# Token choice by a four-way search, and fewer waits between the choice and the experts

### Which function is being tuned?

```python
L, D, N_EXPERTS, cap = 2048, 1024, 16, 256   # d_ff of an expert: 2048

def expert_choice_moe(h, w_router, w_gate, w_up, w_down):
    aff = softmax(einsum('bld,de->ble', h, w_router), axis=-1)
    gates, idx = top_k(swapaxes(aff, 1, 2), cap)      # each expert takes its 256 best tokens
    xs = h[idx]                                       # per batch
    a = silu(einsum('becd,edf->becf', xs, w_gate)) * einsum('becd,edf->becf', xs, w_up)
    y = einsum('becf,efd->becd', a, w_down) * gates[..., None]
    return zeros(L, D).at[idx].add(y)                 # per batch
...
h = layer_norm(ALPHA * h + expert_choice_moe(h, ...), ln3_g, ln3_b)
```

### What does the change do?

The search takes 14 steps in place of 28, and each divides the interval in four. A step counts at three thresholds: VectorE counts what lies below the first and the second, ScalarE sums the signs of threshold minus affinity for the third. One product adds the rows for the three counts, and one comparison sums how many of the thresholds are held. The waits of all engines between the choice and the experts are gone; single semaphores stand in their place. List 0's one-hot matrix is made in two halves, list 1 is made in block 1 and list 2 in block 5 of the first expert (each with its one-hot matrix one block earlier), the two gathers of an expert have semaphores of their own, and the loads of blocks 7 to 9 are issued ahead of the second expert's gather. The first expert's transposed rows go to two PSUM banks in turn, read by ScalarE and VectorE in turn. Some semaphores are shared between stages that never use them together.

```diff
-NITER = 28
+NITER = 14
...
-        low, mid, hit, won, cnt = Fb(3712, 1), Fb(3713, 1), Fb(3714, 1), Fb(3715, 1), Fb(3716, 1)
+        low, hits, cnt3, thr3, base3, over3 = Fb(3712, 1), Fb(3713, 1), Fb(3716, 3), Fb(3720, 3), Fb(3724, 3), Fb(3728, 3)
+        step3, most3 = Fb(3732, 3), Fb(3736, 3)
+        signs, under = Fb(5248, 256), Fb(5504, 256)
...
             for it in range(NITER):
-                pe.wait_ge(s_bis, 5 * it + 3)
-                pe.matmul(ps[it % 2][:, 0:1], grp, cnt, start=True, stop=True).then_inc(s_cnt, 1)
+                pe.wait_ge(s_bis, 6 * it + 4)
+                pe.wait_ge(s_rex, it + 2)
+                pe.matmul(ps[it % 2][:, 0:3], grp, cnt3, start=True, stop=True).then_inc(s_cnt, 1)
...
         def rt_act(act):
             act.wait_ge(s_rv, 2)
             act.activation(aff, aff, AF.Exp).then_inc(s_rex, 1)
-
-
+            act.wait_ge(s_afc, 1)
+            for it in range(NITER):
+                act.wait_ge(s_bis, 6 * it + 1 if it else 2)
+                act.activation(signs, affT, AF.Sign, bias=thr3[:, 2:3], scale=-1.0, accum_out=cnt3[:, 2:3]).then_inc(s_rex, 1)
 
         def rt_dve(dve):
+            for i in range(3):
+                dve.memset(step3[:, i:i + 1], float(i + 1))
+                dve.memset(thr3[:, i:i + 1], (i + 1) / 4.0)
+                dve.memset(most3[:, i:i + 1], (T - CAP, T - CAP, T - 2 * CAP)[i])
+            dve.memset(low, 0.0).then_inc(s_bis, 2)
...
-            dve.memset(mid, 0.5).then_inc(s_bis, 1)
-            dve.memset(low, 0.0).then_inc(s_bis, 1)
             dve.wait_ge(s_aft, 1)
             dve.tensor_copy(affT, ps[3][:, 0:256]).then_inc(s_afc, 1)
             dve.wait_ge(s_afc, 1)
             for it in range(NITER):
-                half, n = 2.0 ** -(it + 1), 5 * it
-                total = ps[it % 2][:, 0:1]
-                dve.wait_ge(s_bis, n + 1)
-                dve.tensor_scalar(maskT, affT, mid, 0.0, ALU.is_ge, ALU.add, accum_out=cnt).then_inc(s_bis, 1)
+                quarter, n = 4.0 ** -(it + 1), 6 * it
+                total = ps[it % 2][:, 0:3]
+                dve.wait_ge(s_bis, n + 1 if it else 2)
+                for i in range(2):
+                    dve.tensor_scalar((maskT, under)[i], affT, thr3[:, i:i + 1], 0.0, ALU.is_lt, ALU.add, accum_out=cnt3[:, i:i + 1]).then_inc(s_bis, 1)
+
+                dve.wait_ge(s_bis, n + 2)
+                dve.scalar_tensor_tensor(base3, step3, quarter / 4, low.broadcast_to([128, 3]), ALU.mult, ALU.add).then_inc(s_bis, 1)
                 dve.wait_ge(s_cnt, it + 1)
-                dve.tensor_scalar(hit, total, float(CAP), half, ALU.is_ge, ALU.mult).then_inc(s_bis, 1)
-
-                dve.scalar_tensor_tensor(won, total, float(CAP), mid, ALU.is_ge, ALU.mult).then_inc(s_bis, 1)
-                dve.wait_ge(s_bis, n + 4)
-                dve.scalar_tensor_tensor(mid, mid, -half / 2, hit, ALU.add, ALU.add).then_inc(s_bis, 1)
-                dve.wait_ge(s_bis, n + 5)
-                dve.tensor_tensor(low, low, won, ALU.max).then_inc(s_bis, 1)
-            dve.wait_ge(s_bis, 5 * NITER + 2)
+                dve.scalar_tensor_tensor(over3, total, 1.0, most3, ALU.mult, ALU.is_le, accum_out=hits).then_inc(s_bis, 1)
+                dve.wait_ge(s_bis, n + 6)
+                dve.scalar_tensor_tensor(thr3, hits.broadcast_to([128, 3]), quarter, base3, ALU.mult, ALU.add).then_inc(s_bis, 1)
+                dve.scalar_tensor_tensor(low, hits, quarter, low, ALU.mult, ALU.add).then_inc(s_bis, 1)
+            dve.wait_ge(s_bis, 6 * NITER + 2)
...
         def moe_sp(sp):
+            sp.wait_ge(s_rix, 9)
             load_ln(sp, 3)
...
+                pool.indirect_dma_start(out=xst3[:, cc, :], out_offset=None, in_=h2_d, in_offset=bass.IndirectOffsetOnAxis(ap=idxu[:, 2 * ex + cc:2 * ex + cc + 1], axis=0)).then_inc(s_gath[cc], 16)
 
         def moe_pool(pool):
             gather_pool(pool, 0)
             for ex in range(16):
+                if ex == 0:
+                    moe_w_pool(pool, 7, 10)
+                    gather_pool(pool, 1)
+                    moe_w_pool(pool, 10, 23)
+                    continue
                 if ex + 1 < 16:
...
         def list_pe(pe, ex):
-            pe.wait_ge(s_oneh, ex + 1)
             if ex:
+                pe.wait_ge(s_oneh, ex + 2)
                 pe.wait_ge(s_ixv, 3 * ex)
             for tc in range(16):
+                if ex == 0 and tc == 0:
+                    pe.wait_ge(s_rix, 9)
+                    pe.wait_ge(s_oneh, 1)
+                if ex == 0 and tc == 8:
+                    pe.wait_ge(s_oneh, 2)
                 ins = pe.matmul(ps[7][:, 0:4], oneh[:, tc, :], rhs4[:, tc * 16 + ex, :], start=tc == 0, stop=tc == 15)
             ins.then_inc(s_ixp, 1)
 
         def xs_piece_pe(pe, ex, q):
             cc, jg = divmod(q, 2)
-            if q == 0:
-                pe.wait_ge(s_gath, 32 * (ex + 1))
-            if 4 * ex + q:
-                pe.wait_ge(s_xca, 4 * ex + q)
+            if jg == 0:
+                pe.wait_ge(s_gath[cc], 16 * (ex + 1))
+            if ex == 0 and q == 2:
+                pe.wait_ge(s_xca, 1)
+            if ex == 0 and q == 3:
+                pe.wait_ge(s_xcv, 1)
+            if ex:
+                pe.wait_ge(s_xca, 4 * ex + q - 2)
+            bank = 6 if ex == 0 and q % 2 else 7
...
-            list_pe(pe, 1)
-            pe.wait_ge(s_ixv, 6)
+            pe.wait_ge(s_ixv, 3)
             for q in range(4):
                 xs_piece_pe(pe, 0, q)
             gate_up_pe(pe, 0)
...
                 down_pe(pe, f)
-                if fb == 1 and ex + 2 < 16:
+                if f == 1:
+                    list_pe(pe, 1)
+                if f == 5 or fb == 1 and 0 < ex < 14:
                     if ex:
                         pe.wait_ge(s_scv, 32 * (ex - 1) + 4)
                     list_pe(pe, ex + 2)
...
-            for q in range(4):
+            for q in range(0, 4, 2):
...
-            dve.tensor_tensor(oneh, iota[:, None, 0:128].broadcast_to([128, 16, 128]), lo3[:, :, ex:ex + 1].broadcast_to([128, 16, 128]), ALU.is_equal).then_inc(s_oneh, 1)
+            if ex == 0:
+                dve.wait_ge(s_rix, 5)
+            n = 8 if ex == 0 else 16
+            for a in range(0, 16, n):
+                dve.tensor_tensor(oneh[:, a:a + n, :], iota[:, None, 0:128].broadcast_to([128, n, 128]), lo3[:, a:a + n, ex:ex + 1].broadcast_to([128, n, 128]), ALU.is_equal).then_inc(s_oneh, 1)
+
+        def xs_piece_dve(dve, q):
+            cc, jg = divmod(q, 2)
+            dve.wait_ge(s_xtr, q + 1)
+            dve.tensor_copy(xs3[0][:, jg * 4:jg * 4 + 4, cc * 128:(cc + 1) * 128], ps4(6)).then_inc(s_xcv, 1)
...
         def moe_dve(dve):
             dve.wait_ge(s_iota, 16)
-            dve.wait_ge(s_acc, 256)
-            for ex in range(2):
-                one_hot_dve(dve, ex)
-                list_dve(dve, ex)
+            one_hot_dve(dve, 0)
+            list_dve(dve, 0)
+            for q in range(1, 4, 2):
+                xs_piece_dve(dve, q)
             hidden_dve(dve, 0)
             for f in range(256):
                 ex, fb = divmod(f, 16)
                 if ex and fb == 0:
                     dve.wait_ge(s_ixv, 3 * ex)
                     sel_dve(dve, ex - 1, 0)
-                if fb == 0 and ex + 2 < 16:
+                if f == 0:
+                    one_hot_dve(dve, 1)
+                if f == 4 or fb == 0 and 0 < ex < 14:
                     one_hot_dve(dve, ex + 2)
...
-                if fb == 1 and ex + 2 < 16:
+                if f == 1:
+                    list_dve(dve, 1)
+                if f == 5 or fb == 1 and 0 < ex < 14:
                     list_dve(dve, ex + 2)
...
                 rt_pe(pe)
-                stage_end(pe, "pe")
                 moe_pe(pe)
...
```

More of the change, by code:

```diff
@@ L705, in build @@
         PBANK = (0, 1, 4)
-        s_hgw = [sem("hg_w_loaded%d" % i) for i in range(3)]
+        s_hgw = [sem("hg_or_kv_w_loaded%d" % i) for i in range(3)]
         s_hgc, s_hgv = sem("hg_consts_loaded"), sem("hg_v_w_loaded")
@@ L1103, in build @@
         s_mxw, s_mem = sem("mix_w_loaded"), sem("mem_loaded")
-        s_kvw = [sem("kv_w_loaded%d" % i) for i in range(3)]
+        s_kvw, KV0 = s_hgw, (96, 80, 80)
         s_mxm, s_mxt = sem("mix_product"), sem("mix_transposed")
@@ L1133, in kv_pe @@
                 pe.wait_ge(s_kvs, n)
-            pe.wait_ge(s_kvw[n % 3], 16 * (n // 3 + 1))
+            pe.wait_ge(s_kvw[n % 3], KV0[n % 3] + 16 * (n // 3 + 1))
             w = kvw[n % 3]
@@ L1229, in build @@
         nla = cols[:, 23:24]
-        s_xqw = [sem("xq_w_loaded%d" % i) for i in range(4)]
+        s_wgu = [sem("xq_or_gate_up_w_loaded%d" % i) for i in range(7)]
+        s_xqw, WGU0 = s_wgu[0:4], (32, 32, 32, 32, 0, 0, 0)
         s_xqp, s_xqa, s_xqv = sem("xq_projected"), sem("xq_stored_scalar"), sem("xq_stored_vector")
@@ L1531, in rt_dve @@
             dve.wait_ge(s_rix, 4)
-            dve.scalar_tensor_tensor(loTM, hiTM, -128.0, pos, ALU.mult, ALU.add)
```

(41 more changed lines are left out.)

### What does the profiler show before the change?

One profiled execution on the slowest core, in us unless ns is written; L12 is line 12 of the kernel. 1 busy time (PEld: TensorE's weight loads), 2 busy tenths in 40 slices (PEclk: granted clock), 3 DMA queues, 4 the chain that ended last, 5 costly groups with the idle time before them and its releaser, 6 DMA issues.

```text
span 2660.4 us, 39692 instructions; the slowest of 8 cores (2639.5 to 2660.4 us)
## 1 busy us (share of the span) xinstructions
PE 2264.0 (85%) x12151; PEld 1813.4 (68%) x12151; DVE 1374.3 (52%) x2587; ACT 897.8 (34%) x1563; POOL 467.9 (18%) x764
## 2 busy tenths in 40 slices
PE   5789999879989699998398998888999899998873
PEld 4644444437778498787387887777887777887761
DVE  5546767654885443365413444434444444444468
ACT  5357767754774544432011111111111111111113
POOL 0000000001553000001022222222222222222214
PEclk9899989979998799997579999999999999999995
DMA  6110000001111223112879999999999999999962
GB/s 213 33 29 20 13 13 9 1 28 51 33 33 39 97 80 112 48 72 98 284 234 336 335 337 340 337 337 336 335 335 335 340 337 338 337 340 337 338 206 119
DMA packets 101730, 504.91 MB, mean 190 GB/s; under 512 B 13189, under 2 KB 14234, under 8 KB 66842
## 3 DMA queue, kind: packets, MB, share of 16 engines
q0 software_dynamic: 87840, 459.68, 54.1%
q1 hardware_dynamic: 13690, 42.71, 4.9%
HBM read 483.46 MB, written 16.78 MB: 188 GB/s over the span
## 4 chain that ended last, share of the span: by engine, by line
PE 57%; DMA 15%; DVE 14%; issue 7%; ACT 5%; DVEq 1%; SPq 1%; POOL 0%; ACTq 0%; PEld 0%; PEldq 0%; POOLq 0%
PE psum L1632 13%; DMA SR<-w_gate_up 12%; PE psum L1659 6%; PE psum L374 5%; PE psum L467 5%; PE psum L1091 4%; DVE acc L1758 3%; PE psum L1645 3%; PE psum L440 3%; PE psum L1608 3%; PE psum L454 3%; PE psum L1619 1%; PE psum L223 1%; DMA RB<-w_gate_up 1%; ACT SR L546 1%
## 5 line engine op out<-in xcount | busy, mean ns | idle before, releaser
L1632 PE MATMUL psum<-RB,SR 128*128 128x256 f32 x3264 | 451.4, 293 | 42.1 <-DMA SR<-w_gate_up 40.7
L1632 PEld LDWEIGHTS psum<-RB,SR 128*128 128x128 f32 x3264 | 426.5, 199 | 75.0 <-issue 69.1
L1744 DVE TENSOR_TENSOR RB<-sgt,psum 128x256 fp32r<-128x256 f32 x256 | 107.6, 420 | 629.6 <-ACT sgt L1694 629.6
L1694 ACT ACTIVATE sgt<-psum 128x256 f32<-128x256 f32 x256 | 98.1, 383 | 884.2 <-PE psum L1632 884.2
L1758 DVE TENSOR_TENSOR acc<-acc,psum 128x512 f32<-128x512 f32 x480 | 306.5, 679 | 1.8 <-PE psum L1659 1.6
L546 ACT ACTIVATE SR<-psum 128x1024 fp32r<-128x1024 f32 x256 | 259.3, 1025 | 110.0 <-PE psum L454 93.9
L1659 PE MATMUL psum<-RB 128*128 128x512 f32 x960 | 265.5, 398 | 11.2 <-DVE RB L1751 11.2
L374 PE MATMUL psum<-RA,SR 128*128 128x512 f32 x896 | 228.4, 405 | 9.8 <-DMA SR<-w_hg 8.0
L1587 POOL DMA_DIRECT2D SR<-w_down x204 | 108.4, 532 | 723.6 <-PE psum L1645 707.9
L1645 PE MATMUL psum<-SR,RB 128*128 128x512 f32 x816 | 219.8, 391 | 0.0
L579 DVE TENSOR_TENSOR zacc<-zacc,SR 128x1024 f32<-128x1024 f32 x160 | 195.8, 1224 | 30.5 <-ACT SR L546 19.1
(11 more groups left out here) (282 smaller groups left out, 3361.7 us busy)
## 6 DMA issues: line engine op xcount, KB each, us to landing
SR<-w_gate_up POOLq DMA_DIRECT2D x204, 1024.0 KB
SR<-w_down POOLq DMA_DIRECT2D x204, 512.0 KB
RB<-w_gate_up POOLq DMA_DIRECT2D x52, 1024.0 KB, 50.6
RB<-w_down POOLq DMA_DIRECT2D x52, 512.0 KB, 52.6
x<-x SPq DMA_DIRECT2D x16, 512.0 KB, 4.5
SR<-w_hg POOLq DMA_DIRECT2D x16, 512.0 KB, 3.9
kvw<-w_kv POOLq DMA_DIRECT2D x16, 512.0 KB, 3.8
h<-wos SPq DMA_DIRECT2D x16, 512.0 KB, 2.6
```

What stands on the lines that cost most here:

```text
L1632: ins = pe.matmul(ps[4 + f % 2][:, h * 256:(h + 1) * 256], wgu_b[i][:, h, j, :], xs3[ex % 2][:, j, :], start=j == 0, stop=j == 7)
L1744: dve.tensor_tensor(actT[f % 2], sgt[f % 2], ps[4 + f % 2][:, 256:512], ALU.mult).then_inc(s_hid, 1)
```

### How fast was the old version?

| what | value |
|---|---|
| median of 3 runs | 2661.76 us (2658.48 to 2757.96) |
| the profiled execution | 2661.93 us |
| its span on the slowest core, core 4 | 2660.4 us |
| spans of the 8 cores | 2639.5 to 2660.4 us |
| TensorE busy | 2264.0 us, 85% |
| VectorE busy | 1374.3 us, 52% |
| ScalarE busy | 897.8 us, 34% |
| choice of tokens, from the router's maximum to the first one-hot matrix | 1251.8 to 1317.7 us |
| first product of the first expert | 1345.6 us |
| moved by the DMA engines | 504.91 MB |

### Faster or slower?

The edit saved 0.56% of the run time.

| | before | changed |
|---|---|---|
| median, all runs side by side (38 each) | 2663.1 us | 2648.62 us |
| ratio | | 0.9944, 95% interval 0.9927 to 0.9961 |
| spans of the 8 cores, profiled execution | 2639.5 to 2660.4 us | 2625.0 to 2647.8 us |

The change makes the kernel faster by 0.56% of 2663 us, 15 us, within 2%. The forecast was 21 to 22 us.

The account below looks back on a forecast made before the run. Transfers at 335 GB/s were taken to set the end from the first expert on, moving it with the first product. Savings of 25 us, less give-backs at both gathers, left 21 to 22 us: 2640 us predicted, range 2630 to 2652 us.

Parts of the forecast that it names:

- From the first expert on the transfers set the end: Expert stage: weight transfers at 335 GB/s bound it, so the end moves with the first product nearly one for one.
- A new step takes 2.4 us: Search: 28 steps of 1.84 us (51.6 us) become 14 of 2.4 us (34 us), saving 17 to 18 us.
- Drain and halved one-hot matrix: Between search and first gather: perhaps 1 us saved by the drain, 1.1 us of 2.29 us by halving the matrix.
- the later list: Ahead of the first expert: making list 1 later frees TensorE earlier, saving 3 us of its wait.
- the two banks: First expert's four transpositions: two banks cut them from 8.0 us to 5.3 us.
- full queues: First gather: issued near 1308 us, it queues behind seven blocks' weights and the copy of h2, giving back some 2 us.
- The second gather's place: Expert stage: second gather moves among full transfers, 1 MB or 3 us, of which about 1.5 us was already exposed.
- The way to the other side: Search and first gather: ScalarE's pass makes a step 3.7 us and the gather waits for full queues, about 2667 us.

### Why the forecast had the sign and missed a third of the size

The main cause. The kernel is faster because the first expert starts 19.5 us earlier, and behind it the transfers of the weights set the pace at 335 GB/s in either kernel, so that a start moved early moves the end. The start moves because the search is 19 us shorter and because the step behind it, VectorE's one-hot matrix, no longer waits for the copy of h2, the 8 MB from which the experts gather and to which their results are added. The search alone gives nothing: with only the new search the kernel took as long as before (ratio 1.0, 0.9956 to 1.0044), VectorE waiting 22.4 us for the copy on the slowest core. With the search and only that wait moved to the first addition, it took 2654.3 to 2660.2 us, as long as the whole change on the same chip within the spread (2656.2 to 2660.8 us). With the whole change but the old search put back, it took 6.6 us less than the kernel before, by medians.

Point by point, with what the forecast said first:

- *From the first expert on the transfers set the end, which moves with the first product.* Right. The rate of the stretch is 335 before and 336 GB/s after, and the end moved by 15.5 us of 19.5 us; the missing 4.0 us have a cause of their own, below.
- *A new step takes 2.4 us, 14 of them 34 us; 17 to 18 us are saved.* The size was right: 2.36 us a step, 51.4 us down to 32.4 us, less 0.6 us for a later start of the first step. The condition was never named: the search's microseconds are on the path only if nothing else ends with it. The one-hot matrix waited for the copy of h2 too, which in the kernel before had landed only 0.1 to 4.4 us, depending on the core, before that matrix started. So almost nothing of the search was to be had while that wait stood. The diff moved the wait, and that this term came out right owes to that, not to the forecast's reasoning. (28 steps of 1.84 us are 51.5 us, where the forecast had 51.6 us.)
- *Drain and halved one-hot matrix save 2.1 us.* 1.5 us measured (19.9 to 18.4 us), 0.3 us of it the drain ahead of the one-hot matrix.
- *From the gather's issue to the first product 3.7 us are saved: 3 us by the later list, 2.7 us by the two banks, less 2 us for full queues.* This is the step that failed by most: 17.4 us became 17.8 us. The two halves of the rows landed 10.7 and 13.1 us after their issues, in place of 5.8 and 5.3 us. The forecast saw the collision and gave it 2 us. With the old search put back in the changed kernel, so that the gather is issued after the transfers, the same stretch took 10.1 us: the later list, the two banks and the wait for half a gather at a time are worth 7.2 us there, and the collision took 7.7 us. Where TensorE has to wait for the rows anyway, the later list has next to nothing to save: with list 1 (the second expert's tokens) and the second gather put back ahead of the first expert, the first product came only 1.0 us later (75.8 against 74.8 us).
- *The second gather's place gives back 1.5 us.* 4.0 us measured, and 3.3 us of it came back when list 1 and that gather were put ahead again. This too was mis-sized. The gather had been taken for half exposed already; in fact it filled a gap in which the engines had nothing else to move (173 GB/s for 5 us before, 0 after).
- *The way to the other side: a step as long as two old ones, 3.7 us, and a gather that waits for full queues, 2667 us.* It did not come: ScalarE's sum ends 0.3 us ahead of VectorE's second count. Nor do its two halves go together: with the old search in the changed kernel the search took 51.4 us as before, and the gather, issued 74.9 us after the router's maximum, found the queues empty.

Summed: 18.4 + 1.5 - 0.4 - 4.0 = 15.5 us, against 17.5 + 2.1 + 3.7 - 1.5 = 21.8 us.

The changed kernel's gather is slow because it shares the DMA engines with the loads around it. In the changed kernel's profile, weights issued ahead of the gather were still landing 2.4 to 7.4 us after its issue, and the last norm's parameters (SyncE's queue) landed 69 to 74 us after the router's maximum, the gathered rows at 65 to 73 us. With the norm's parameters (1 MB) issued behind the gather, its halves landed after 9.3 and 9.7 us in place of 11.2 and 13.8 us. With the weights of blocks 5 and 6 (3 MB) issued behind it, they landed after 9.0 and 10.1 us; no weights were then in flight at its issue, and SyncE's loads, the other traffic, ended some 10 us earlier too. The Trainium skill, "DMA: Bandwidth & Descriptors", section "Queues, rings and completion order", says that each DMA engine takes turns between the queues that it has work for, a packet at a time. By that rule the gather shares the engines with SyncE's loads even when its own queue is empty; the 9.0 and 10.1 us, against 5.8 and 5.3 us with nothing in flight in the kernel before, agree. What the order within GpSimd's own queue costs, no run here shows apart.

What stays open: how the 4.0 us divide between the gather's 1 MB (3 us at 335 GB/s) and lists 1 and 2 within the first expert, which may delay the release of buffers; the place of the gather was not tried without that of the list. The time behind the first product differs by 6 to 13 us between the cores of one execution, but the loss came out in all three comparisons: 4.0 us in the kernels before and changed, 4.0 us against the kernel with only the search and the moved wait, 3.2 us with the old search put back against the new search alone (four cores).

### What carries over to other kernels?

Before a stage is shortened, look what else ends with it: find every wait that stands behind the stage, and when each transfer awaited there had landed, on each core. Here a copy had landed 0.1 to 4.4 us before its wait, behind a stage of 66 us, and 19 us saved in the stage turned into a wait for it. The idle time shown at that wait did not tell this, as it was 0.33 us whether the copy had landed 0.1 or 4.4 us before. Then find the real user of that data and wait there. And where a small dependent transfer follows large prefetches, moving its issue forward moves it into their traffic, here at 7.7 us: put the loads needed last behind it, and leave in the gap behind the start what can run there for nothing.

### What did the runs show that was not expected?

- A gather's issue takes longer beside a VectorE pass. With the one-hot matrix of list 1 running (2.28 us), the DMA_INDIRECT took 2.40 us, in the kernel before, with the search and the moved wait, and with list 1 ahead; without it, 1.04 us. The Trainium skill, "SBUF — State Buffer", section "Terms", tells of a pair of ports that VectorE and GpSimd share and only one of them can hold, where the loser blocks until the other's instruction is done. In the kernel before the one-hot matrix ends 1.48 us after the start of the issue (1327.43 us and 2.28 us long, against 1328.23 us), and the issue takes 1.36 us more. That is in line with it; no run here shows it apart.
- The norm's two broadcast loads of 0.5 MB landed 4.0 and 5.2 us after their issue in the kernel before, with nothing else in flight, and 23.1 and 26.1 us after it in the changed one (slowest core of each), though they stood in another queue than the weights.
- Chips differ by as much as the change is worth. The changed kernel took 2656.2 to 2660.8 us on one chip, where its median elsewhere is 2648.62 us; in 1000 us of the expert stage a core moved 333 to 335 MB there, 336 to 338 MB in the first profile. Kernels compare only beside each other.
